# Delta rule of layer 1: queries of the last 256 tokens only, and the constants table fetched in two parts

### What does this kernel compute?

```python
# shapes: x (1, 256, 1024), ctx (1, 256, 1024); two layers, 6 delta-rule heads of 64, chunks of 64 tokens
def delta_inputs(qkv, a, b, conv_w, a_log, dt_bias):
    qkv = jax.nn.silu(centred_depthwise_conv(qkv, conv_w).astype(jnp.float32))
    q, k, v = jnp.split(qkv, 3, axis=-1)
    ...
    q = l2_normalize(q.reshape(shp)) * (DN_HEAD_DIM ** -0.5)
    k = l2_normalize(k.reshape(shp))
    ...

def gated_delta_chunked(q, k, v, g, beta, s0):
    ...
    a_mat = jnp.where(strict, jnp.einsum('bhncd,bhnsd->bhncs', kb, k) * decay, 0.0)
    ...
    qk = jnp.where(incl, jnp.einsum('bhncd,bhnsd->bhncs', q, k) * decay, 0.0)
    q_dec = q * jnp.exp(gcum)[..., None]
    ...
    def step(s, inp):
        qk_i, qd_i, kd_i, u_i, w_i, gt_i = inp
        v_new = u_i - jnp.einsum('bhck,bhkv->bhcv', w_i, s)
        o_i = jnp.einsum('bhck,bhkv->bhcv', qd_i, s) + jnp.einsum('bhcs,bhsv->bhcv', qk_i, v_new)
        s = s * gt_i[..., None, None] + jnp.einsum('bhck,bhcv->bhkv', kd_i, v_new)
        return s, o_i
    ...

def delta_bidirectional(ctx_in, lat_in):
    oc_f, s_f = gated_delta_chunked(qc, kc, vc, gc[:, :, 0], bc[:, :, 0], s0)
    ...
    ox_f, _ = gated_delta_chunked(qx, kx, vx, gx[:, :, 0], bx[:, :, 0], s_f)
    ...

def reference(x, c, ctx, c_ctx, ...):
    for layer in range(DEPTH):
        last = layer == DEPTH - 1
        ...
        px = split_columns(hx @ w_in[layer])
        pc = split_columns(hc @ w_in[layer])
        dn_c_in = delta_inputs(pc[0], ...)
        dn_x_in = delta_inputs(px[0], ...)
        dn_o_c, dn_o_x = delta_bidirectional(dn_c_in, dn_x_in)
        ...
        if not last:
            ...
        ...
    return rms_norm(x, final_norm_g)
```

### What was edited?

In layer 1 the three q tiles of the delta rule are projected, convolved, passed through Silu and normalised for columns 256 to 511 only (`qkv_from`). In the delta rule's steps 0 and 1 of layer 1 the score matmuls multiply the keys by the keys alone, not by queries and keys, and VectorE scales that half only; GpSimd's product with q is made with the buffer itself there. The constants table is reordered so that what is needed first (identity, ones, block mask, `K_SUM`) is its first 388 columns; these are fetched at the beginning, and the other 2,736 columns after ring slot 8, with a semaphore of their own that three engines wait for once before the parts that read them.

```diff
--- before.py
+++ after.py
@@ -77,8 +77,8 @@
 assert sum(MOE_W) == FFN_EXPERT
 
 
-(K_ID, K_ONE, K_BLK, K_INC, K_UNIT, K_PAIR, K_OUT, K_LVL, K_COS, K_SIN, K_ROT, K_BAND, K_IOTA, K_SUM, K_FOLD, K_END) = np.cumsum(
-    [0, P, P, P, 2 * P, CHUNK, 2 * CHUNK, 2 * CHUNK, 2 * UPPER * CHUNK // 2, SEQ, SEQ, P, 2 * N_TOK, CAP, 4, QUAD]).tolist()
+(K_ID, K_ONE, K_BLK, K_SUM, K_INC, K_UNIT, K_PAIR, K_OUT, K_LVL, K_COS, K_SIN, K_ROT, K_BAND, K_IOTA, K_FOLD, K_END) = np.cumsum(
+    [0, P, P, P, 4, 2 * P, CHUNK, 2 * CHUNK, 2 * CHUNK, 2 * UPPER * CHUNK // 2, SEQ, SEQ, P, 2 * N_TOK, CAP, QUAD]).tolist()
 
 (H_C, H_S, H_CT, H_ST, H_WIN, H_FEAT, H_END) = np.cumsum(
     [0, 2 * SEQ, 2 * SEQ, 2 * SEQ, 2 * SEQ, 2 * 2 * HY_CH, SEQ]).tolist()
@@ -358,6 +358,7 @@
         mod_summed, mod_final = sem("mod_summed"), sem("mod_final")
         setup_in, rows_in, router_in = sem("setup_in"), sem("rows_in"), sem("router_in")
         mod_copied = sem("mod_copied")
+        tables_in = sem("tables_in")
         mod_used, mod_folded, mod_parts = sem("mod_used"), sem("mod_folded"), sem("mod_parts")
         mod_ready = sem("mod_ready")
         sq_act, sq_dve = sem("sq_act"), sem("sq_dve")
@@ -595,7 +596,7 @@
             for s, (loads, _) in enumerate(plan):
                 if s == 0:
 
-                    sp.dma_start(con[:, :], a["k_con"]).then_inc(setup_in, 16)
+                    sp.dma_start(con[:, 0:K_INC], a["k_con"][:, 0:K_INC]).then_inc(setup_in, 16)
                     sp.dma_start(hT[:, 0:4, :].rearrange("p (t k) n -> p t (k n)", t=2),
                                  a["ctx"][0].rearrange("(t p) n -> p t n", p=P)).then_inc(setup_in, 16)
                     sp.dma_start(hT[:, 4:8, :].rearrange("p (t k) n -> p t (k n)", t=2),
@@ -612,6 +613,8 @@
                     sp.wait_ge(pool_chain, 2)
                     for dst, src in row_loads(0)[:ROW_LOADS]:
                         sp.dma_start(dst, src).then_inc(rows_first, 16)
+                elif s == EARLY:
+                    sp.dma_start(con[:, K_INC:K_END], a["k_con"][:, K_INC:K_END]).then_inc(tables_in, 16)
                 elif s == EARLY + 1:
                     for dst, src in row_loads(0)[ROW_LOADS:]:
                         sp.dma_start(dst, src).then_inc(filter_first, 16)
@@ -790,6 +793,10 @@
         def pair_of(ap, w):
 
             return ap[:, 0:2 * w].rearrange("p (a n) -> p a n", a=2)
+
+        def qkv_from(layer, i):
+
+            return SEQ if layer == N_LAYERS - 1 and i < PAIRS else 0
 
         def read_before(n):
 
@@ -1018,7 +1025,8 @@
                     pe.wait_ge(sq_ready, m + 1)
                     if i:
                         pe.wait_ge(ln_ready, m)
-                    T.matmul(ps[7][:, :], blk, sqb[:, i % 2, :], start=True, stop=True).then_inc(sum_ready, 1)
+                    c = slice(qkv_from(layer, i), N_TOK)
+                    T.matmul(ps[7][:, c], blk, sqb[:, i % 2, c], start=True, stop=True).then_inc(sum_ready, 1)
 
                 scores(0)
                 scores(1)
@@ -1087,9 +1095,13 @@
                         for n, hf in enumerate(HALF):
                             for odd in (n, 1 - n):
                                 r_ = HALF[odd]
-                                last = T.matmul(ps[5 + odd][hf, j * P:(j + 1) * P].rearrange("p (a b) -> p a b", a=2),
-                                                qkv[r_, PAIRS + j, tokens(u, d, hf)],
-                                                qkv[r_, j:PAIRS + j + 1:PAIRS, tokens(u, d, hf)], start=True, stop=True)
+                                if wants_o(layer, u):
+                                    out_ = ps[5 + odd][hf, j * P:(j + 1) * P].rearrange("p (a b) -> p a b", a=2)
+                                    moving = qkv[r_, j:PAIRS + j + 1:PAIRS, tokens(u, d, hf)]
+                                else:
+                                    out_ = ps[5 + odd][hf, j * P + CHUNK:(j + 1) * P]
+                                    moving = qkv[r_, PAIRS + j, tokens(u, d, hf)]
+                                last = T.matmul(out_, qkv[r_, PAIRS + j, tokens(u, d, hf)], moving, start=True, stop=True)
                     last.then_inc(kq_ready, 1)
 
                 def level_b(i, lv):
@@ -1388,7 +1400,8 @@
                                                     hT[:, k, (2 * half + tt) * P:(2 * half + tt + 1) * P],
                                                     wide(s)[:, k, 0:ABV], start=(k == 0), stop=(k == KT - 1))
                         else:
-                            t0 = lo if in_tiles[n - 2][0] in ("z", "hy", "q") else 0
+                            kind, i = in_tiles[n - 2]
+                            t0 = lo if kind in ("z", "hy", "q") else qkv_from(layer, i) if kind == "dn" else 0
                             if n >= 4:
                                 who, per, upto = read_before(n - 4)
                                 pe.wait_ge(who, layer * per + upto)
@@ -1400,6 +1413,7 @@
                             filter_step(layer, FILTER_AFTER.index(n))
                     s += 1 + (LATE_WITH[j] if layer == 0 else 0)
                 pe.wait_ge(filter_dve, (layer + 1) * FILTER_DVE)
+                pe.wait_ge(tables_in, 16)
                 gate_sums(layer)
                 hyena(layer, lo)
                 attention(layer)
@@ -1792,9 +1806,10 @@
                     ac.wait_ge(sum_ready, m + 1)
                     if i >= 2:
                         ac.wait_ge(unit_used, m - 1)
-                    A.activation(unit[:, i % 2, :], ps[7][:, :], ACT.Ln, bias=eps_col).then_inc(ln_ready, 1)
+                    c = slice(qkv_from(layer, i), N_TOK)
+                    A.activation(unit[:, i % 2, c], ps[7][:, c], ACT.Ln, bias=eps_col).then_inc(ln_ready, 1)
                     ac.wait_ge(ln_ready, m + 1)
-                    A.activation(unit[:, i % 2, :], unit[:, i % 2, :], ACT.Exp, scale=-0.5).then_inc(unit_ready, 1)
+                    A.activation(unit[:, i % 2, c], unit[:, i % 2, c], ACT.Exp, scale=-0.5).then_inc(unit_ready, 1)
 
                 for it in range(len(todo) + 1):
                     if it < len(todo):
@@ -1930,7 +1945,8 @@
                     if kind == "dn":
                         who, per, upto = read_before(n)
                         ac.wait_ge(who, layer * per + upto)
-                        link(A.activation(qkv[:, i, :], qkv[:, i, :], ACT.Silu))
+                        c = slice(qkv_from(layer, i), N_TOK)
+                        link(A.activation(qkv[:, i, c], qkv[:, i, c], ACT.Silu))
                         if n in (5, 9):
                             filter_step(layer, n // 9)
                         continue
@@ -2302,8 +2318,9 @@
 
                 def to_unit(i):
                     ve.wait_ge(unit_ready, layer * 2 * PAIRS + i + 1)
-                    V.scalar_tensor_tensor(out=qkv[:, i, :], in0=qkv[:, i, :], scalar=(HEAD ** -0.5 if i < PAIRS else 1.0),
-                                           in1=unit[:, i % 2, :], op0=ALU.mult, op1=ALU.mult).then_inc(unit_used, 1)
+                    c = slice(qkv_from(layer, i), N_TOK)
+                    V.scalar_tensor_tensor(out=qkv[:, i, c], in0=qkv[:, i, c], scalar=(HEAD ** -0.5 if i < PAIRS else 1.0),
+                                           in1=unit[:, i % 2, c], op0=ALU.mult, op1=ALU.mult).then_inc(unit_used, 1)
 
                 for it in range(len(todo) + 3):
                     if it <= len(todo):
@@ -2359,10 +2376,15 @@
                     ve.wait_ge(kq_ready, count_of(layer, u, 2, d))
                     hs = slice(odd, DN_HEADS, 2)
                     a, q = a_of(layer, u), q_of(layer, u)
-                    out_ = aq[:, q:a + 1:a - q, d, :].rearrange("p w (h c) -> p h w c", h=DN_HEADS)[:, hs]
-                    V.tensor_tensor(out_, ps[5 + odd][:, 0:HW].rearrange("p (h w c) -> p h w c", h=PAIRS, w=2),
-                                    decay[:, hs, :].unsqueeze(2).to_broadcast([P, PAIRS, 2, CHUNK]),
-                                    ALU.mult).then_inc(aq_ready, 1)
+                    both = ps[5 + odd][:, 0:HW].rearrange("p (h w c) -> p h w c", h=PAIRS, w=2)
+                    if wants_o(layer, u):
+                        out_ = aq[:, q:a + 1:a - q, d, :].rearrange("p w (h c) -> p h w c", h=DN_HEADS)[:, hs]
+                        ins = V.tensor_tensor(out_, both, decay[:, hs, :].unsqueeze(2).to_broadcast([P, PAIRS, 2, CHUNK]),
+                                              ALU.mult)
+                    else:
+                        out_ = aq[:, a, d, :].rearrange("p (h c) -> p h c", h=DN_HEADS)[:, hs]
+                        ins = V.tensor_tensor(out_, both[:, :, 1], decay[:, hs, :], ALU.mult)
+                    ins.then_inc(aq_ready, 1)
 
                 def first_inverse(u):
                     x = XT[:, x_of(layer, u)]
@@ -2531,7 +2553,7 @@
                                              ps[n][:, 0:2 * ABV].rearrange("p (a b) -> p a b", a=2))
                     elif kinds[n] == "dn":
                         i = in_tiles[n - 2][1]
```

(10 more changed lines are left out.)

### What did one profiled run look like?

How to read it: one execution, slowest core, us unless ns; L and a number is a source line. 1 busy time by engine, 2 the same in 40 slices (tenths; PEclk the granted TensorE clock), 3 DMA queues, 4 the chain that set the end, 5 groups by cost and what they waited for, 6 DMA issues and landing times.

```text
span 2400.8 us, 37965 instructions
## 1 busy us (share of the span) xinstructions
PE 2203.7 (92%) x15957; PEld 1344.0 (56%) x15958; DVE 820.1 (34%) x1626; ACT 295.5 (12%) x636; POOL 119.1 (5%) x138
## 2 busy tenths in 40 slices
PE   6999889999999999999889989999999999888885
PEld 4445568734444444447578843999369963332323
DVE  2798555523556554443645330100110010101101
ACT  2010341120000000211411110000010000000001
POOL 0000112121000000100122100000000000000000
PEclk8999989999999999999988989999999999999998
DMA  9456000024434343233000189967898769999994
GB/s 355 154 170 167 1 2 4 3 71 159 136 119 168 109 158 111 88 85 109 0 3 4 59 317 405 369 231 292 313 405 346 273 221 405 409 406 410 406 409 186
DMA packets 198916, 482.30 MB, mean 201 GB/s; under 512 B 34369, under 2 KB 87832, under 8 KB 198377
## 3 DMA queue, kind: packets, MB, share of 16 engines
q1 hardware_dynamic: 197737, 477.11, 53.9%
q0 software_dynamic: 1024, 2.89, 0.4%
HBM read 478.88 MB, written 1.05 MB: 200 GB/s over the span
## 4 chain that ended last, share of the span: by engine, by line
PE 36%; DMA 6%; SPq 5%; DVE 2%; issue 2%; ACT 1%; PEldq 0%; DVEq 0%; PEld 0%; POOL 0%; ACTq 0%
PE bank L1506 9%; PE bank L1497 8%; PE bank L1585 5%; SPq L633 5%; DMA work<-in_moe_w_down 4%; PE bank L1568 3%; PE bank L1477 2%; PE bank L1102 2%; DMA qz<-in_moe_w_gate 1%; PE bank L1337 1%; PE bank L1114 1%; DMA ring<-in_moe_w_down 1%; DMA ring<-in_moe_w_gate 1%; PE bank L1637 1%; PE bank L992 0%
## 5 line engine op out<-in xcount | busy, mean ns | idle before, releaser
L1348 PE MATMUL bank<-hT,ring 128*128 128x512 f32 x704 | 307.1, 597 | 4.0 <-ACT hT L1722 3.4
L1396 PE MATMUL bank<-hT,ring 128*128 128x512 f32 (+1 forms) x704 | 263.6, 535 | 0.0
L1348 PEld LDWEIGHTS bank<-hT,ring 128*128 128x128 f32 x704 | 134.5, 192 | 175.1 <-issue 172.4
L1396 PEld LDWEIGHTS bank<-hT,ring 128*128 128x128 f32 x704 | 133.3, 190 | 127.4 <-issue 122.6
L1497 PE MATMUL bank<-ring,work 128*64 128x512 f32 (+1 forms) x768 | 144.7, 524 | 19.8 <-DVE xT L2701 6.6
L2680 DVE TENSOR_TENSOR work<-work,bank 128x512 f32<-128x512 f32 (+1 forms) x24 | 14.9, 620 | 424.0 <-PE bank L1497 424.0
L1358 PE MATMUL bank<-work,ring 128*128 128x512 f32 x352 | 152.7, 592 | 0.0
L1506 PE MATMUL bank<-work,ring 128*128 128x144 f32 x832 | 110.6, 289 | 5.3 <-issue 5.2
L1497 PEld LDWEIGHTS bank<-ring,work 128*64 128x64 f32 x768 | 54.5, 139 | 106.5 <-issue 79.8
L1358 PEld LDWEIGHTS bank<-work,ring 128*128 128x128 f32 x352 | 66.9, 190 | 84.2 <-issue 68.6
L1506 PEld LDWEIGHTS bank<-work,ring 128*128 128x128 f32 x832 | 106.3, 192 | 6.1 <-issue 6.1
(11 more groups left out here) (364 smaller groups left out, 2689.5 us busy)
## 6 DMA issues: line engine op xcount, KB each, us to landing
ring<-in_moe_w_down SPq DMA_DIRECT2D x128, 512.0 KB, 14.1
ring<-in_moe_w_gate SPq DMA_DIRECT2D x112, 512.0 KB, 13.4
ring<-in_w_mod SPq DMA_DIRECT2D x96, 512.0 KB, 5.9
ring<-in_moe_w_up SPq DMA_DIRECT2D x96, 512.0 KB, 13.5
work<-in_moe_w_up SPq DMA_DIRECT2D x96, 512.0 KB, 14.3
qz<-in_moe_w_gate SPq DMA_DIRECT2D x80, 512.0 KB, 13.4
work<-in_moe_w_down SPq DMA_DIRECT2D x64, 512.0 KB, 13.9
ring<-in_w_in SPq DMA_DIRECT2D x38, 512.0 KB, 4.7
```

Source lines behind the costliest of these rows:

```text
L1348: last = T.matmul(ps[2 * ft + which][:, lo:N_TOK], wide(sg + which)[:, k, ft * P:(ft + 1) * P], hT[:, k, lo:N_TOK], start=(k == 0), stop=( ...
L1396: last = T.matmul(ps[n % 4][:, t0:N_TOK], wide(s)[:, k, half * P:(half + 1) * P], hT[:, k, t0:N_TOK], start=(k == 0), stop=(k == KT - 1))
```

### How long did it take before?

| | |
|---|---|
| time, median of 3 runs | 2390.22 us (2387.26 to 2397.09) |
| the profiled execution | 2402.63 us, its span 2400.8 us |
| TensorE matmul busy | 2203.7 us (92%) |
| VectorE busy | 820.1 us (34%) |
| ScalarE busy | 295.5 us (12%) |
| GpSimd busy | 119.1 us (5%) |
| DMA | 482.30 MB, mean 201 GB/s |
| granted TensorE clock, mean | 0.964 |

### What did the forecast say?

The prediction took TensorE to bound the kernel where the change mainly acts; 10.5 + 4 + 3 = 17.5 us, discounted to 17, gave 2373 us, with a range of 2364 to 2385.

### Did it help?

Faster: a run takes 0.71% less time than it did.

The kernel after the change takes 2376.21 us (median of 20 runs, 2369.29 to 2391.42) beside 2394.32 us for the kernel before (20 runs on the same chip, 2387.26 to 2398.66). The ratio is 0.9929, with a 95% interval of 0.9917 to 0.9941: faster by 17 us, with 14 to 20 us as the interval. The profiled execution took 2372.87 us.

The account below looks back on a forecast made before the run.

Parts of the forecast that it names:

- 10.5 for the projection: Layer 1's projection: three q tiles of 16 records go from 512 to 256 columns, 48 x 0.218, or 10.5 us.
- 4 for norms, scores and scalings together: Layer 1's attention and delta rule: narrower norm matmuls, score matmuls and VectorE scalings together taken as 4 us.
- 3 for the start: Kernel start: TensorE's first transposes wait less for setup transfers; 3 us taken of 3.9 us.
- the middle term: Layer 1's norm matmuls, score matmuls and VectorE scalings, from which the forecast took 4 us.
- the idea that the saved columns would turn into waits: Filter steps between projection tiles, or VectorE in the delta rule, would absorb the saving, leaving about 2395 us.
- The 3.9 us reckoned from 1.40 MB at 359 GB/s: Kernel start: 1.40 MB of the table moved after slot 8, at the next stretch's DMA rate, is 3.9 us.
- part of the delay comes back later: Kernel start: the DMA engines are saturated there, so only 3 us of 3.9 us were taken.
- 1.9 us for the norms: Layer 1's norm matmuls: six cost 7.5 us, three lose half their columns, up to 1.9 us.
- 2.5 for the scores: Layer 1's delta rule: half of the score records lose half their columns, 96 x 26 ns, 2.5 us.
- 1 for the scalings: Layer 1's delta rule: eight of sixteen VectorE scalings shrink from 548 ns to about 0.3 us; 1 of 2 us counted.
- The mis-sized step: Layer 1's delta rule: half the score columns priced at half, 2.5 us, plus 1 us of VectorE scalings, in the chain.
- The forecast's bad case: A lower granted clock in a stretch that ran at full clock, or columns turned into waits, leaving about 2395 us.

### Why the forecast held, and which term of it was too large

The measured gain is 17 us (2376.21 beside 2394.32 us, ratio 0.9929, 14 to 20 us), or 16.0 us (standard error 0.9) when executions are brought to the same granted clock. The forecast was 17 us, as 10.5 for the projection, 4 for norms, scores and scalings together, and 3 for the start. The total held, and so did the two outer terms; the middle term came out 1.4 us too large, which the timed runs alone hardly tell from nothing (standard error about 1.1), but its parts can be priced from the traces.

**The main cause is the projection in layer 1.** TensorE is busy there for 127.3 of 127.6 us, at a granted clock of 1.00, while VectorE is busy for less than half of the stretch and the DMA engines for a third. The forecast reckoned 48 records x 0.218 us. With the whole change made, the stage went from 127.6 to 117.4 us, 10.2 us less. With only the matmuls' slice put back to 512 columns, and all else of the change kept, the stage took 127.7 us again and the kernel was 11.8 us (standard error 1.1) slower than with the change, at equal clock. That leaves no room for the idea that the saved columns would turn into waits, for VectorE or for the filter steps that stand between the projection tiles. The price of a column was constant: 437 and 219 ns for records of 512 and 256 columns before, 435 and 220 after. The Trainium skill's page "FP8 and Floating Point Precision", section "TensorE Precision Notes", says that true FP32 takes four passes through the array; eight matmuls of 512 columns at 4 columns' time each and 2.4 GHz would be 6.8 us by it, an estimate. The trace agrees: 16 records x 0.435 us are 7.0 us.

**The start earned 3.2 us where 3 were taken, by two misses that point opposite ways.** The 3.9 us reckoned from 1.40 MB at 359 GB/s were 3.5 at the first transposes, and the step that took them down to 3, "part of the delay comes back later, since the DMA engines are saturated there", shows in no trace: no wait for a transfer came in. That the term came out right is in part luck. With only the table's split made, the first transposes started at 9.33 us instead of 12.79 and the first projection tile at 53.79 us instead of 56.95; at equal clock the kernel was 3.2 us faster (1.0). Until 57 us the DMA share is 0.98, but TensorE in that stretch waits for ScalarE and at the bounds of phases, not for weights, and behind it the share is 0.55, so there is room for the postponed bytes. Even when the rest of the table was fetched immediately behind the setup transfers, ahead of the modulation weights, the first projection tile came 2.4 us earlier, and no wait for weights came in. In this kernel the saturated queue gave nothing back, because nobody was waiting at its end. (The five kernels with the late fetch have that tile 1.9 to 4.6 us earlier than before.)

**Norms, scores and scalings were put at 4 us and earned about 2.6.** What is left of the 16.0 us after 10.2 for the projection and 3.2 for the start is 2.6 us (standard error about 1.1). The kernel with the narrow norms, scores and scalings but the projection in full, timed together with the one that has the table's split alone, was 1.1 us faster than that one (1.2). The forecast added up to 1.9 us for the norms, 2.5 for the scores and 1 for the scalings, and took 4 of these 5.4.

The norms were sized about right. They are matmuls one at a time between the attention's, and the three narrow ones went from 4.2 to 2.5 us, 1.7 us less. The attention's chain carries this in full. From the second norm matmul to the last, at a granted clock of 1.00 in both, the kernel before and the kernel after take

```profile
1175.56:1200.84 25.28, 24.50 (x120) 13.38 (x119) 15.53 (x51) 18.41 (x40) 3.12 (x3) 1.00 0.00 0
```

```profile
1160.21:1184.63 24.42, 23.64 (x120) 13.37 (x119) 15.12 (x50) 17.54 (x40) 3.12 (x3) 1.00 0.00 0
```

Two narrowed norms save 0.86 us, 0.43 each, and 0.43 us is what one norm matmul has lost:

```profile
1181.93 1.13 PE L1021 MATMUL bank<-work,con 128*128 128x512 f32 x2
```

```profile
1166.15 0.70 PE L1029 MATMUL bank<-work,con 128*128 128x256 f32 x2
```

This stretch is 24.42 or 24.43 us in all four profiled kernels with narrow norms, and 25.27 us in the one with the table's split alone. Three norms at full clock are worth 1.3 us by this.

The mis-sized step is the one that took half the columns of the scores for half the price, and counted these 2.5 us and 1 us of VectorE's scalings as time in the chain. In the projection, a long stream of matmuls on full tiles, half the columns were half the price. In the small score matmuls (64 rows, 64 columns of weights) they were not: 49 ns for a record of 128 columns and 36 ns for one of 64, so 96 records save 1.2 us, not 2.5. At a granted clock of 1.00 it is the same: 22 of these records took 0.82 us with 128 columns and 0.52 us with 64. What the forecast could have priced is the columns taken and not half of the record. Experiments on the whole kernel agree with the smaller size: narrowing the scores in five steps (in three of them the kernel leaves out query scores that it needs) instead of none, with the rest of the change in place, was worth 2.4 us (standard error 1.6) at equal clock, 0.5 us a step instead of 1.75; putting them back in full in the two steps that the change narrows cost 0.7 us (1.4). VectorE's scalings fell by 1.6 us, from 8.4 to 6.8, but the waits moved. These are the idle times ahead of the scalings, by what ended them, in the kernel before

```profile
L2363 DVE TENSOR_TENSOR work<-bank,work x16: 518/548/558, 1208.8 to 1302.9; 128x384 f32<-128x384 f32 x16
its engine sat idle before it (us, times) until:
  PE bank L1090: 7.0, 5
```

and in the kernel after, for the narrow ones:

```profile
L2386 DVE TENSOR_TENSOR work<-bank,work x8: 319/352/358, 1193.5 to 1223.3; 128x192 f32<-128x192 f32 x8
its engine sat idle before it (us, times) until:
  PE bank L1104: 4.3, 1
  ACT work L1850: 2.8, 1
```

Before, every wait ahead of a scaling ended with a score matmul, 7.0 us in all. After it is 8.3 us, 0.9 of them ahead of the eight wide scalings that are left, and 2.8 us of the waits ahead of the narrow ones end with ScalarE, whose decay factors the same instruction needs; a shorter score matmul cannot shorten those. How what the norms leave of the 2.6 us divides between scores and scalings is not settled: no run changed the one without the other.

**The two profiled executions differ by 29.8 us, and about 13 of them are not the change.** Attention and delta rule, where TensorE has gaps, run partly at the lower of its two clock levels, and how long differs from execution to execution. Those levels are 1.2 and 2.4 GHz; the Trainium skill's page "TensorE: Matmul & The Clock Gate", section "What's actually happening", describes a gate that sets the clock by how busy TensorE has been, and in these traces the projection, with TensorE busy almost without a gap, stands at 1.00, and attention and delta rule, with gaps, at 0.82 to 0.93. Gaps alone do not tell the level here, since the end of the feed-forward part, where TensorE is busy for 358.3 of 434.0 us in the kernel before, stands at 0.99. Layer 0's attention and delta rule took 203.2 us at a clock of 0.91, 200.8 at 0.93 and 206.2 at 0.90 in kernels that are the same there. Over 86 executions the time falls by 1.85 us for each 0.001 of mean granted clock (standard error 0.13); the two profiled executions, at 0.964 and 0.970, are 11 us apart by it. The forecast's bad case, a lower clock where it was full, did not come: the projection stage ran at 1.00 with and without the change. Nor was a part of the gain lost behind it, as the forecast had it: from the first matmul of layer 1's output projection to the end it was 1051.9 us before and 1048.1 us after.

### What carries over to other kernels?

Take columns from a matmul where the window shows TensorE busy for all of its length at full clock, and count them in full; for small matmuls between waits take the price of the narrow form from a row that has it, or take off the columns' own time, not half of the wide form, and count it only if the wait behind it ends with that piece. A first load that many things wait for is worth splitting even when the DMA engines are saturated, as long as what is pushed back has nobody waiting at its end. For effects of a few microseconds, compare stages at the same granted clock or fit the clock out; two single traces can be wrong by more than the effect.

### What did the runs show that was not expected?

The clock's price. A difference of 0.03 in the granted clock of one 200 us stage moved that stage by 5.4 us with the same instructions, more than the scores and norms of this change are worth together, and the run with the fewest score columns had the slowest delta rule of layer 1 (189.6 us at a clock of 0.82). VectorE's instructions keep their length all the while (the full-width scaling takes 548 to 551 ns on the mean in each kernel that has it in layer 1); TensorE's do not. The first norm matmul of layer 1 took 1.91 us in the kernel before, at a granted clock of 0.50, and the five behind it 1.12 to 1.13 us at 1.00.

The clock is not all of the spread. Ahead of the last transposes the engines have almost nothing to do, and TensorE waits there, in code that no kernel here changes, for 11.8 us in the kernel before and 11.1 us in the kernel after, but for 3.8 us with the table's split alone:

```profile
PE bank L1670 <- PEq L685: 11.8, 1, 11.8
```

```profile
PE bank L1674 <- PEq L688: 3.8, 1, 3.8
```

Over the seven profiled kernels it is 3.8 to 4.2 us in three and 9.9 to 11.8 us in four. What ends this wait is open; it is one more reason not to read a few microseconds from two single traces.
